# An eight-core encoder block: output blocks of 1024 columns in PE's two column halves, half a power table on GpSimd, and 16 prefetched weight units

## The edit

A block now has 1024 output columns: PE's upper column half makes the first 512 of them, the lower the other 512, both over all k, so no sum is needed and the turn is a plain transpose of 128 columns. The 40 blocks become 20 (gate and up side by side in one "F"). x and w_u come in groups of 1, 1, 2, 4, 4, 2, 2 k, most of them in slots of the ring. The ring begins with 16 slots, of which 3 are given away after the first stage. The power table holds 16 of the 32 group pairs: VectorE makes the first half in the first stage, GpSimd the second half in place, in the new step "power1", after the transposes "tab0" to "tab3" and its part of "bu7". PE's "tab4" waits for it.

```diff
-FIRST = 14
-LENT = (2, 5, 8)
-PLACES = [8 * i for i in range(FIRST)] + [174.5, 182.5, 190.5]
+FIRST = 16
+LENT = (2, 5, 6)
+PLACES = [8 * i for i in range(14)] + [128.5, 136.5] + [174.5, 182.5, 190.5]
...
+GROUPS = ((0, 1, 144.5, 146.5), (1, 1, 150.5, 152.5), (2, 2, 156.5, 160.5), (4, 4, 104, 128.5), (8, 4, 80, 88),
+          (12, 2, 144.5, 148.5), (14, 2, 156.5, 160.5))
...
-ORDER = ["kv", "u_turn", "b_turn", "q0:0-1", "bu0", "q0:1-2", "bu1", "q0:2-3", "bu2", "q0:3-4", "bu3", "tab0",
-         "q1:0-1", "turn q0", "q1:1-2", "past0", "q1:2-3", "tab1", "q1:3-4", "scan0 1-2",
...
-         "g1:0-1", "turn g0", "past3", "g1:1-2", "scan0 5-8", "bias", "g1:2-3", "join0", "bu4", "g1:3-4", "bu5", "entry0",
-         "g2:0-1", "turn g1", "bu6", "tab4", "fix0 3-5", "g2:1-2", "bu7", "g2:2-3", "past4", "tab5", "fix0 5-8", "g2:3-4",
+ORDER = ["kv", "u_turn", "b_turn", "q0:0-1", "bu0", "bu1", "q0:1-2", "bu2", "bu3", "tab0", "q0:2-3", "past0", "tab1",
+         "scan0 1-3", "q0:3-4", "past1", "tab2", "g0:0-1", "turn q0", "scan0 3-5", "past2", "tab3", "g0:1-2", "past3",
+         "scan0 5-8", "g0:2-3", "bu4", "bu5", "join0", "g0:3-4", "bu6", "bu7", "power1", "entry0",
+         "g1:0-1", "turn g0", "tab4", "past4", "tab5", "fix0 3-5", "g1:1-2", "past5", "tab6", "fix0 5-8", "g1:2-3", "past6", "tab7", "bias",
+         "scan1 1-3", "g1:3-4", "past7", "scan1 3-5", "g2:0-1", "turn g1", "scan1 5-8", "g2:1-2", "join1", "entry1", "g2:2-3",
...
-        power = at("power", [P, GP, 2, POS], 112)
+        power = at("power", [P, HP, 2, POS], 112)
...
+        def double(v, mine, scratch_, n, g0, g1):
+
+            gs, m = slice(g0, g1), g1 - g0
+            old, new = slice(POS - 1 - n, POS - 1), slice(POS - 1 - 2 * n, POS - 1 - n)
+            t = scratch_[:, 0:2 * m * n].rearrange("p (g r e) -> p g r e", g=m, r=2)
+            a_re, a_im = (power[:, gs, r:r + 1, POS - 1 - n:POS - n].to_broadcast([P, m, 2, n]) for r in range(2))
+            mine.count(v.tensor_tensor(power[:, gs, :, new], power[:, gs, :, old], a_re, ALU.mult))
+            mine(v.tensor_tensor(t, power[:, gs, :, old], a_im, ALU.mult))
+            mine.count(v.tensor_tensor(power[:, gs, 0, new], power[:, gs, 0, new], t[:, :, 1], ALU.subtract))
+            mine(v.tensor_tensor(power[:, gs, 1, new], power[:, gs, 1, new], t[:, :, 0], ALU.add))
...
+                elif step == "power1":
+
+                    pool.wait_ge(tab_done, 8)
+                    pool.wait_ge(dup_ready, 8)
+                    mine(v.tensor_copy(power[:, :, :, POS - 2], lam[:, 8:10, HP:].rearrange("p r g -> p g r")))
+                    for n in (1, 2, 4, 8, 16):
+                        double(v, mine, b_tmp, n, 0, 16)
+                    for n, m in ((32, 8), (64, 4)):
+                        for g0 in range(0, HP, m):
+                            double(v, mine, b_tmp, n, g0, g0 + m)
+                    v.tensor_copy(col[:, 1:2], vecs[:, 0:1]).then_inc(power_ready, 1)
+                    spread(1)
...
-                        k = UK * i + j
-                        rows = slice(64 * (k % 2), 64 * (k % 2) + 64)
-                        ins = mm(acc[nb % 2][rows, :], still[job[0]][:, k, :], w[:, j, :], start=k < 2, stop=k >= kt - 2)
-                    ins.then_inc(units_done, 1)
+                        for e, u in enumerate(us):
...
+                            rows = slice(64 * e, 64 * e + 64)
+                            ins = mm(acc[nb % 2][rows, :], still[job[0]][:, k, :], k_tiles(ring[PLACE[u]], NB)[:, j, :],
+                                     start=k == 0, stop=k == kt - 1)
+                    ins.then_inc(units_done, 2)
...
-                    pe.wait_ge(power_ready, 1)
+                    pe.wait_ge(power_ready, 1 + ct // 4)
...
-                        ins = mm(turn[nb % 2][:, TOK * i:TOK * i + TOK], g_sb[nb % 2][:, P * i:P * i + P], both[:, :],
-                                 start=True, stop=True)
+                        ins = flip(turned_into[:, i], g_sb[nb % 2][:, P * i:P * i + P], ident[:, :])
```

More of the change, by code:

```diff
@@ L61, in chain @@
     return out
-DEPTH_OF = {"q": KT, "g": KT, "b": HT, "l": HT, "a": HT, "o": KT, "G": KT, "U": KT, "d": FT}
-ORDER = ["kv", "u_turn", "b_turn", "q0:0-1", "bu0", "q0:1-2", "bu1", "q0:2-3", "bu2", "q0:3-4", "bu3", "tab0",
[10 rows of a table removed]
-ORDER += chain([f"a{n}" for n in range(4)]) + ["turn a3"] + chain([f"o{n}" for n in range(4)]) + ["turn o3"]
-_ff = chain([f"{w}{n}" for n in range(DFF // NB) for w in ("G", "U")])
-ORDER += [_ff[0], "norm2"] + _ff[1:] + [f"turn U{DFF // NB - 1}"] + chain([f"d{n}" for n in range(4)]) + ["turn d3", "out"]
+DEPTH_OF = {"q": KT, "g": KT, "b": HT, "l": HT, "a": HT, "o": KT, "F": KT, "d": FT}
+FFN = DFF // NB
+ORDER = ["kv", "u_turn", "b_turn", "q0:0-1", "bu0", "bu1", "q0:1-2", "bu2", "bu3", "tab0", "q0:2-3", "past0", "tab1",
[6 rows of a table added]
+ORDER += ["turn l0"] + chain(["a0", "a1"]) + ["turn a1"] + chain(["o0", "o1"]) + ["turn o1"]
+_ff = chain([f"F{n}" for n in range(FFN)])
+ORDER += [_ff[0], "norm2"] + _ff[1:] + [f"turn F{FFN - 1}"] + chain(["d0", "d1"]) + ["turn d1", "out"]
 UNITS, INDEX, BLOCK, BEGUN = [], {}, {}, {}
@@ L87, with weight_unit @@
         continue
-    for _i in range(*map(int, _part.split("-"))) if _part else range(2 if _job == "kv" else DEPTH_OF[_job[0]] // UK):
-        INDEX[_job, _i] = len(UNITS)
-        UNITS.append((_job, _i))
     if _job != "kv":
         BLOCK.setdefault(_job, len(BLOCK))
-def unit_index(job, i):
-    return i if job == "kv" else int(job[1:]) * (DEPTH_OF[job[0]] // UK) + i
-def last_unit(job):
-    return INDEX[job, DEPTH_OF[job[0]] // UK - 1] + 1
-FIRST = 14
-LENT = (2, 5, 8)
-PLACES = [8 * i for i in range(FIRST)] + [174.5, 182.5, 190.5]
+    for _i in range(*map(int, _part.split("-"))) if _part else range(2 if _job == "kv" else DEPTH_OF[_job[0]] // UK):
+        for _side in range(1 if _job == "kv" else 2):
+            INDEX[_job, _i, _side] = len(UNITS)
+            UNITS.append((_job, _i, _side))
+def weight_unit(job, i, side):
+    if job == "kv":
+        return "k", i
+    per, n = DEPTH_OF[job[0]] // UK, int(job[1:])
+    if job[0] == "F":
+        return "GU"[side], n * per + i
+    return job[0], (2 * n + side) * per + i
+def last_unit(job):
+    return INDEX[job, DEPTH_OF[job[0]] // UK - 1, 1] + 1
+FIRST = 16
+LENT = (2, 5, 6)
+PLACES = [8 * i for i in range(14)] + [128.5, 136.5] + [174.5, 182.5, 190.5]
+FIRST_SLOTS = (0, 1, 2, 3, 4, 5, 6, 7, 8, 9, 13, 14, 15, 10, 11, 12)
 GROWS = {}
-for _step, _ring, _slots in (("past7", 11, (5,)), ("scan1 4-6", 12, (16,)), ("g7:2-4", 13, (2, 14)), ("b0:1-2", 15, (15,)),
-                             ("turn o0", 16, (8,))):
+for _step, _ring, _slots in (("scan1 5-8", 13, (18,)), ("b0:1-2", 14, (2, 16)), ("b1:1-2", 16, (17,)), ("a1:0-1", 17, (5,)),
+                             ("turn o0", 18, (6,))):
     GROWS[BEGUN[_step] + _ring] = _slots
 PLACE, BEFORE, NTH = {}, {}, {}
-_last, _count = {p: None for p in range(FIRST)}, {p: 0 for p in range(len(PLACES))}
+_last, _count = {p: None for p in FIRST_SLOTS}, {p: 0 for p in range(len(PLACES))}
 for _u in range(len(UNITS)):
@@ L128 @@
 TILES = ((1, 0), (2, 0), (3, 0), (0, 0), (0, 1), (1, 1), (2, 1), (3, 1))
[L131 to L134, removed]
+LEVELS = {2: ((1, 0, 16), (2, 0, 16), (4, 0, 16)), 3: ((8, 0, 16),), 4: ((16, 0, 16),), 5: ((32, 0, 8),), 6: ((32, 8, 16),),
+          7: ((64, 0, 5),), 8: ((64, 5, 10),), 9: ((64, 10, 16),)}
+GROUPS = ((0, 1, 144.5, 146.5), (1, 1, 150.5, 152.5), (2, 2, 156.5, 160.5), (4, 4, 104, 128.5), (8, 4, 80, 88),
+          (12, 2, 144.5, 148.5), (14, 2, 156.5, 160.5))
+GROUP_OF = {_k: (_g, _k - _k0) for _g, (_k0, _n, _, _) in enumerate(GROUPS) for _k in range(_k0, _k0 + _n)}
 WARM = 14
@@ L176, in build @@
         ring = [at(f"ring{i}", [P, UNIT], kb) for i, kb in enumerate(PLACES)]
-        power = at("power", [P, GP, 2, POS], 112)
[L179 to L187, removed]
+        power = at("power", [P, HP, 2, POS], 112)
+        x_raw, x_low, w_raw, w_low = [], [], [], []
+        for g, (_, n, x_kb, w_kb) in enumerate(GROUPS):
+            x_raw.append(at(f"x_raw{g}", [P, n, T], x_kb))
+            x_low.append(at(f"x_low{g}", [P, n, T], x_kb, F32R))
+            w_raw.append(at(f"w_raw{g}", [P, HT, n * P], w_kb))
+            w_low.append(at(f"w_low{g}", [P, HT, n * P], w_kb, F32R))
+        xk_hi = [at(f"xk_hi{i}", [P, T], kb, F32R) for i, kb in enumerate((174.5, 168.5))]
+        wk_hi = [at(f"wk_hi{i}", [P, HALF], kb, F32R) for i, kb in enumerate((176.5, 170.5))]
+        bs_t = at("bs_t", [P, 2, GP, GC], 72)
+        p_tmp = at("p_tmp", [P, 1024], 76)
         xg = at("xg", [P, 2, KT, TOK], 182.5)
@@ L199, in build @@
         mask = at("mask", [P, GT], 204.3125)
[L200 to L204, removed]
-        g_sb = [at(f"g_sb{i}", [P, NB], 164.5 + 2 * i) for i in range(2)]
[L206 to L210, removed]
+        u_past = [at("u_past0", [P, QT, NB], 144.5), at("u_past1", [P, QT, NB], 174.5)]
```

(178 more changed lines are left out.)

98 lines of the change are left out of this document (39 added, 59 removed), and 9 rows, old and new, of the table ORDER.

## The program it belongs to

```python
h = rms_norm(x, norm1_g)
proj = h @ w_in                       # 2048 x 6400: u (1024), q (1024), k, v (128 each), two gates (2048 each)
y_a = s5_mixer(u, ...)                # complex diagonal scan, 64 groups x 64 states, then gelu, z*sigmoid(z@w_glu+b_glu)
y_b = sink_window_attention(q, k, v, sinks)
merged = sigmoid(gate_a) * (y_a @ w_a) + sigmoid(gate_b) * (y_b @ w_b)
x = x + merged @ w_o
h2 = rms_norm(x, norm2_g)
x = x + (silu(h2 @ w_gate) * (h2 @ w_up)) @ w_down      # 2048 x 5632, twice, and 5632 x 2048
out = rms_norm(x, normf_g)
```

## The kernel as it stood

| what | before |
|---|---|
| median of 3 runs | 773.01 us (771.68 to 773.42) |
| the profiled execution, its own time | 774.75 us |
| its span, slowest core (core 6) | 773.0 us |
| PE busy / DVE / ACT / POOL | 79% / 27% / 16% / 10% |
| mean HBM rate over the span | 305 GB/s |
| weight queue q1, share of 16 engines | 90.9% |
| chain that ended last | DMA 57%, PE 38%, issue 2% |

### Its profile

The page is one execution under the profiler, slowest core; times in us unless marked ns, Lnnn a source line. Parts: engine busy times, 40 slices in busy tenths (PEclk is TensorE's granted clock), DMA queues, the critical chain, the costliest instruction groups (busy, mean ns, idle before and its releaser), DMA issues.

```text
span 773.0 us, 7944 instructions; the slowest of 8 cores (763.5 to 773.0 us)
## 1 busy us (share of the span) xinstructions
PE 612.9 (79%) x3299; PEld 287.0 (37%) x3299; DVE 209.1 (27%) x390; ACT 120.6 (16%) x209; POOL 74.4 (10%) x75
## 2 busy tenths in 40 slices
PE   7999999993979998987767776676667676667675
PEld 6888885541534443332222222222222221212121
DVE  4999940484898211100100000000000000000001
ACT  5333343240221111011100000000000000000001
POOL 0355226005014000000000000000000000000000
PEclk9888899996989999999999999999999999999998
DMA  8999917895899999999999999999999999999992
GB/s 219 279 286 302 303 62 209 243 328 179 284 328 342 341 332 344 345 334 342 339 337 344 342 331 340 342 342 336 334 342 337 332 344 345 339 338 333 344 328 78
DMA packets 53459, 236.66 MB, mean 306 GB/s; under 512 B 6800, under 2 KB 25360, under 8 KB 26544
## 3 DMA queue, kind: packets, MB, share of 16 engines
q1 hardware_dynamic: 52352, 233.85, 90.9%
q10 hardware_dynamic: 864, 1.72, 0.7%
q0 software_dynamic: 208, 0.59, 0.4%
HBM read 235.56 MB, written 0.52 MB: 305 GB/s over the span
## 4 chain that ended last, share of the span: by engine, by line
DMA 57%; PE 38%; issue 2%; DVE 1%; ACT 1%; SPq 0%; DVEq 0%
DMA ring<-w_G 18%; DMA ring<-w_d 17%; DMA ring<-w_U 17%; PE acc L976 16%; PE side L915 6%; DMA ring<-w_o 4%; PE turn L915 3%; PE acc L915 3%; PE turn L1132 3%; PE side L1039 1%; PE side L1050 1%; PE side L1064 1%; DMA wk<-w_u 1%; PE side L1111 1%; PE side L1002 0%
## 5 line engine op out<-in xcount | busy, mean ns | idle before, releaser
L976 PE MATMUL acc<-ring,xg 128*64 128x512 f32 x1024 | 250.7, 615 | 78.1 <-DMA ring<-w_G 38.2
L976 PEld LDWEIGHTS acc<-ring,xg 128*64 128x64 f32 x1024 | 66.2, 138 | 224.9 <-issue 128.0
L976 PE MATMUL acc<-ring,m_t 128*64 128x512 f32 x352 | 86.1, 613 | 41.6 <-DMA ring<-w_d 40.9
L1132 PEld LDWEIGHTS turn<-both,g_sb 128*128 128x128 f32 x400 | 49.1, 193 | 45.8 <-issue 33.8
L976 PEld LDWEIGHTS acc<-ring,m_t 128*64 128x64 f32 x352 | 22.2, 138 | 103.0 <-DMA ring<-w_d 69.4
L1132 PE MATMUL turn<-both,g_sb 128*128 128x64 f32 x400 | 55.9, 283 | 3.6 <-ACT g_sb L532 3.6
L532 ACT ACTIVATE g_sb<-acc,col 128x512 f32<-128x512 f32 x22 | 15.1, 687 | 207.0 <-PE acc L976 205.5
L880 DVE SCALAR_TENSOR_TENSOR s_c<-s_b,turn 128x256 f32<-128x256 f32 x11 | 4.6, 421 | 128.6 <-ACT s_b L611 128.6
L532 ACT ACTIVATE g_sb<-acc 128x512 f32<-128x512 f32 x18 | 10.7, 597 | 181.5 <-PE acc L976 181.5
L884 DVE TENSOR_TENSOR m_t<-s_c,turn 128x256 f32<-128x256 f32 x11 | 4.6, 422 | 125.7 <-PE turn L1132 125.7
L887 DVE TENSOR_TENSOR x<-x,turn 128x256 f32<-128x256 f32 x4 | 1.7, 422 | 130.4 <-PE turn L1132 130.4
(11 more groups left out here) (200 smaller groups left out, 589.0 us busy)
## 6 DMA issues: line engine op xcount, KB each, us to landing
ring<-w_G SPq DMA_DIRECT2D x44, 1024.0 KB, 34.8
ring<-w_U SPq DMA_DIRECT2D x44, 1024.0 KB, 33.7
ring<-w_d SPq DMA_DIRECT2D x43, 1024.0 KB, 33.6
ring<-w_g SPq DMA_DIRECT2D x32, 1024.0 KB, 9.0
ring<-w_o SPq DMA_DIRECT2D x16, 1024.0 KB, 33.3
wk<-w_u SPq DMA_DIRECT2D x16, 512.0 KB, 9.6
ring<-w_q SPq DMA_DIRECT2D x8, 1024.0 KB, 12.6
ring<-w_b SPq DMA_DIRECT2D x8, 1024.0 KB, 11.7
```

Source lines behind the costliest of these rows:

```text
L976: ins = mm(acc[nb % 2][rows, :], still[job[0]][:, k, :], w[:, j, :], start=k < 2, stop=k >= kt - 2)
L1132: ins = mm(turn[nb % 2][:, TOK * i:TOK * i + TOK], g_sb[nb % 2][:, P * i:P * i + P], both[:, :], start=True, stop=True)
```

## Expected

The weight stream was taken to bound the kernel from about 200 us on. Loading 12 us later, less 1 us for an earlier start, plus 1 us for a wider last block, was written as 773 + 11 = 784 us, 8 in 10 between 775 and 791.

## Measured

Slower: a run takes 1.6% more time than it did.

The changed kernel takes 785.31 us (median of 8 runs, 783.3 to 787.08) against 773.1 us: 1.0157 times the time before, 95% interval 1.0139 to 1.0176, or 12.2 us more. The profiled execution took 783.3 us, the shortest of the eight; its span is 781.4 us, 8.4 us more than the 773.0 us of the one before, which was a long one (774.75 us against its median of 773.1).

The account below looks back on a forecast made before the run.

Parts of the forecast that it names:

- From 200 us on the weight stream sets the end, and turns saved on PE are off the path: From about 200 us on: DMA engines 0.98 to 1.00 busy at some 338 GB/s, so PE's 20 turns fewer save nothing.
- At 200 us as much has landed as before, and two extra slots only make up for the later restart: Near 200 us: some 32 to 33 units landed before, 33 after, with 13 slots instead of 11.
- The same amount is loaded 12 us later: At the queue's restart: the next pair of slots is free near 212 us, so equal loading comes 12 us later.
- The estimate for tab4: PE's wait for GpSimd's half table: 33 to 40 us from about 166 us, so tab4 at 200 to 206 instead of 172.
- The small terms: At start and end: less 1 us for an earlier start, 1 us more for a last block with twice-as-wide steps.
- Two more slots are worth 6 us: Ring after the first stage: 13 slots go on instead of 11, two more units loaded, worth 6 us.
- GpSimd alone needs only 20 us: Second half of the power table: GpSimd, alone at its work, needs 20 us, so tab4 runs near 187 us.
- the strongest way to the other side: Tab4 near 187 us and the two extra slots giving their 6 us: 768 us; any faster result got 0.13.

## Afterwards

### Why the prediction was right, and where its terms were off

**The main cause, shown.** The changed kernel is 12.2 us slower because half of the power table is now made by GpSimd in the middle of the kernel (step power1), ahead of the transpose tab4, for which PE stops. While PE stands (21.6 us), no ring slot comes free; the weight queue, with 13 slots to fill, runs dry between 184 and 209 us. But for a short gap near 273 us, the kernel is bound by that queue from then on to its end. With the 44 operations of the table left out, and nothing else changed, the kernel takes 760.6 us, 24.7 us less; with them done twice, 814.0 us, 28.7 us more for a wait that is 31.0 us longer; with the same operations on VectorE, 774.9 us. The mean of the eight cores moves by nearly the same amounts as the slowest one (24.9 us down, 29.8 us up, 9.8 us down). So power1 costs some 25 us, the rest of the change is worth about 12 us, and the difference of the two is the measured loss. (The kernel without the doublings leaves work out, so its 12 us are what the rest of the change gives when the second half of the table is free.)

**"From 200 us on the weight stream sets the end, and turns saved on PE are off the path": right but for one gap.** From 310 to 740 us the DMA share is 1.00 in both kernels, at 339 and 341 GB/s, with PE busy for 307 and 305 of 430 us. Between 210 and 310 us the stream of the changed kernel stopped once more, as told below.

**"At 200 us as much has landed as before, and two extra slots only make up for the later restart": right.** 240 against 241 GB/s over the first 200 us.

**"The same amount is loaded 12 us later": close in size, by errors that cancel.** First, power1 was put at 33 to 40 us, starting at 166 us, and took 32 us from 163.2 us: one of its operations costs 1.06 us for 512 and 0.69 us for 256 elements, where the prediction worked from 1.43 and 0.92 us of scan steps that ran beside VectorE. The estimate for tab4 was 200 to 206 us, and it came at 195.2 us; the next units were used at 206.1 us, not near 212. That makes the loss from 200 to 210 us 2.64 MB, 7.8 us. Second, the queue was taken to be full from the restart on. It moved 1.4 MB less than before between 210 and 310 us, 4 us more. In the new order VectorE comes to the attention's scores only after the second scan's entry1, at 246.3 us. PE stood still for 15.2 us between 241.0 and 257.4 us, 5.4 us at this place before; no load was issued from 242.1 to 263.9 us, and from 270 to 280 us only 241 GB/s were moved. The kernel without the doublings stops there too, for 8.0 to 15.4 us ahead of the same turn, so this loss comes with the order and not with the table.

**The small terms.** The prediction took 1 us off for an earlier start and added 1 us for a wider last block; 12 - 1 + 1 gives 785 us, where it wrote 784. PE reached its stop 1.6 us earlier than before (173.6 against 175.2 us), and from the last turn to the end of the span it is 8.8 us against 8.4 us. That the forecast lies 1.3 us from the median is partly luck: the two errors above are of some 4 us each.

**"Two more slots are worth 6 us": not borne out in full.** With the two slots taken away the slowest core took 2.1 us more (787.4 us) and the mean core 3.5 us, although two units (2.2 MB) less had landed by 200 us on every core. Where the rest went is open.

**Overlooked: PE's old stop.** The prediction uses the stop of 11.7 us in the kernel before only to count units. PE waited in it for a GpSimd operation that ended at 186.9 us, behind GpSimd's part of the scan. In the changed order that operation runs ahead of power1, and without the doublings PE passes the place without a stop of this kind. That most of the 12 us of the rest of the change come from there is read from the traces; it was not tried alone.

**"GpSimd alone needs only 20 us" was the strongest way to the other side.** It needs 32 us. VectorE needs 18.9 us, and the kernel with it, 774.9 us, is still not faster than before: a table half that was made beside PE's work in the first stage, where PE was busy for 95 of the first 100 us, would have to cost almost nothing later as well.

The price per element of GpSimd is the reason. The Trainium skill ("GPSIMD Engine Reference", section "3.1 Elementwise — side-by-side cycle accounting") puts an add of two float32 tensors of 2048 elements at 1.96 times VectorE's time. Here the ratio is smaller, 1.05 to 0.69 us for 512 elements, 1.5 times: the measurement decides.

### What to carry to other kernels

In a kernel that ends with a long stretch bound by weight loads, the price of a change is how many bytes are behind at the moment when the queue runs full for good; compare that number in two traces, window by window. Work that was hidden behind a PE-bound stage is not cheap on an idle engine if a later PE step waits for it while the ring is full, and a larger ring then delays the starvation by two units, not by the length of the wait. Price work for GpSimd by rows in which it runs alone. Whether an earlier start of the table would have saved the time was not tried. And look for further stops of PE behind the first one: here the new order brought one at the softmax, which the prediction did not have, and 4 us of loads were missing behind it.

### What the runs showed of the hardware

**VectorE and GpSimd hold each other up.** While power1 runs in the changed kernel, some of VectorE's small steps of entry0 stretch from about 0.2 us to the length of a GpSimd operation:
```profile
170.02 1.11 DVE L150 TENSOR_TENSOR tmp<-tmp 128x32 f32<-128x32 f32 x1
171.17 1.03 DVE L147 TENSOR_TENSOR tmp<-tmp,a_dup 128x64 f32<-128x64 f32 x1
```
GpSimd's step at 170.02 us took 1.07 us as well. The Trainium skill ("SBUF — State Buffer", section "🔬 SBUF: two separate sides") says that an instruction of VectorE with two SBUF inputs and one of GpSimd exclude each other at a shared pair of ports for a whole instruction; the trace agrees (VectorE's step of the same form: 0.19 us at 237.51 us, 1.11 us here). In the other direction, a 512-element product of GpSimd takes 1.05 us in power1, after VectorE has stopped at 177.3 us, and one of the same size 1.26 to 1.71 us between 240 and 248 us, while VectorE is busy; its operands are others there, and their part in it is not separated.

**The granted clock fell in the load-bound stretch, at the same PE load.** From 310 to 740 us it is 0.99 before and 0.92 after, with PE busy for 307 and 305 us. Before, PE waits for each unit on its own; after, for two at once. The timeline of PE before, then after, and a window of the latter:
```profile
452.52 1.94 PE L976 MATMUL acc<-ring,xg 128*64 128x512 f32 x8 [1.39 <-DMA ring<-w_U]
```
```profile
406.76 5.35 PE L1006 MATMUL acc<-ring,xg 128*64 128x512 f32 x16 [2.17 <-DMA ring<-w_U]
419.29 3.65 PE L1006 MATMUL acc<-ring,xg 128*64 128x512 f32 x16 [2.54 <-DMA ring<-w_U]
```
```profile
408.00:410.00 2.00, 2.00 (x8) 0.74 (x6) 0.00 (x0) 0.00 (x0) 0.00 (x0) 0.50 1.01 340
```
Some pairs of units take 5.35 us instead of 3.65; in the window their granted clock is 0.50, the lower of the two levels, 1.2 instead of 2.4 GHz. A pause of 2.2 us stood before this pair, but one of 2.5 us stood before a pair that took 3.65 us. That the longer pauses are the cause is not shown, and no run was made for it. No cost of it is seen here: 760.6 us were reached at a clock of 0.90 in the same stretch.
